# The last output block of each feed-forward down stage, and the layer norm behind it, by two halves of the tokens

## The diff under test

The eighth output block of a down stage is formed for tokens 0..287 and then for tokens 288..575, and the mean products of the first half stand among the second half's products. Adding to `x`, sums, squares, statistics, normalisation, the mixing for r and its split into high and low parts go by half blocks, in the order first half, second half. r's first two slabs take both slabs per half block, with no lag between them. The final transposes go by tiles 0 and 1, then tiles 2 and 3 with the sample tokens. Semaphore counts follow; two loads of the sink values signal another semaphore, for which TensorE waits in the setup.

```diff
-            def mixed_product(name, before={}, between={}, release=None, lag=0):
+            def mixed_product(name, before={}, between={}, release=None, by_halves=False):
                 ph = PH[name]
-                if lag:
+                if by_halves:
                     for m in range(2):
                         pe.wait_ge(raw_free, m + ph.n0 + 3)
                         pe.wait_ge(acc_free, m + ph.m0 + 1)
-                    for k in range(KB + lag):
-                        for m, km_ in ((0, k), (1, k - lag)):
-                            if 0 <= km_ < KB:
-                                slab(m, m, ph.kb, xh, xl, 0, True, True, name, ks=(km_,))
-                for m in range(2 if lag else 0, ph.slabs):
+                    for b, t0 in halves:
+                        for k in range(KB):
+                            pe.wait_ge(op_ready, KB * (OP[name] + b) + k + 1)
+                            for m in range(2):
+                                high, low_ = xh[:, k, t0:t0 + TH], xl[:, k, t0:t0 + TH]
+                                mm(ps[:, 2 * m + b, 0:TH], wh[:, m, k, :], high, start=(k == 0), stop=False)
+                                mm(ps[:, 2 * m + b, 0:TH], wh[:, m, k, :], low_, start=False, stop=False)
+                                out = mm(ps[:, 2 * m + b, 0:TH], wl[:, m, k, :], high, start=False, stop=(k == KB - 1))
+                                if b == 1 and k == KB - 1:
+                                    out.then_inc(wslot_free, 1)
+                for m in range(2 if by_halves else 0, ph.slabs):
...
+                def last_output():
+                    pe.wait_ge(acc_free, down.m1)
+                    for b, t0 in halves:
+                        for s in range(2):
+                            if b == 0:
+                                pe.wait_ge(raw_free, down.n1 + s + 1)
+                            for k in range(KMAX):
+                                own = s * KMAX + k
+                                high, low_ = hh[:, own, t0:t0 + TH], hidden_of(own)[:, t0:t0 + TH]
+                                mm(ps[:, 2 + b, 0:TH], wh[:, s, k, :], high, start=(own == 0), stop=False)
+                                mm(ps[:, 2 + b, 0:TH], wh[:, s, k, :], low_, start=False, stop=False)
+                                out = mm(ps[:, 2 + b, 0:TH], wl[:, s, k, :], high, start=False, stop=(own == FB - 1))
+                                if b == 1 and s == 0 and k == 7:
+                                    norm_half(2 * i_ffn + 1, 0)
+                            if b == 1:
+                                out.then_inc(wslot_free, 1)
+                            elif s == 1:
+                                out.then_inc(ev("half_done"), 1)
...
-                with nc.tensor.Fori(1, KB // 2) as i:
+                with nc.tensor.Fori(1, KB // 2 - 1) as i:
                     two_outputs(i)
+                one_output(KB - 2)
+                last_output()
...
+            def norm_half(i_ln, b):
+                pe.wait_ge(ev("ln_acc"), LN_BASE[i_ln] + LN_ACC[1] + 2 * b)
+                for src, bank in ((0, 4), (1, 6)):
+                    mm(ps[:, bank + b, 0:TH], const("mean"), half(lnw[:, src, :], b), start=True, stop=True).then_inc(ev("ln_mean"), 1)
...
-            norm(1)
+            norm_half(1, 1)
...
-            norm(3)
-            pe.wait_ge(ev("ln_var"), 4)
...
+            norm_half(3, 1)
...
+            pe.wait_ge(acc_free, PH["dn1"].m1 + 2)
+            for j in range(KB):
+                pe.wait_ge(ev("ln_x"), KB * LN_PART[3] + j + 1)
+                tiles_turned(j, (0, 1))
+            pe.wait_ge(ev("ln_var"), LN_PART[3] + 2)
+            for j in range(KB):
+                for _ in range(3):
+                    mm(ps[:, 7, 3 * P:4 * P], const("mean"), ident, start=True, stop=True)
+                pe.wait_ge(ev("ln_x"), KB * (LN_PART[3] + 1) + j + 1)
+                tiles_turned(j, (2, 3))
+                if j == KH - 1:
+                    pe.wait_ge(ev("y_taken"), 1)
+                    for before in range(KH - 1):
+                        samples_turned(before)
+                if j >= KH - 1:
+                    samples_turned(j)
```

ScalarE's order in the norm (`mt4` is the mixing buffer as four half blocks; a unit `u` is block `u % 8` of half `u // 8`):

```diff
+                square(0)
+                if i_ln == 1:
+                    split_high(following(ph.name), 0, 0)
+                deviation(0)
+                normed(0)
+                normed(1)
+                square(1)
+                normed(2)
+                if i_ln == 1:
+                    split_high(following(ph.name), 1, 1)
+                normed(3)
+                if i_ln == 1:
+                    act.wait_ge(wslot_free, ph.n1 + 2)
+                    mixed_own(0)
+                    mixed_own(1)
+                for u in range(4, 2 * KB + (4 if i_ln == 1 else 0)):
+                    if u == 6:
+                        deviation(1)
+                    if u < 2 * KB:
+                        normed(u)
+                    if i_ln == 1:
+                        mixed_part(u - 4)
+                        if u - 2 < 2 * KB:
+                            mixed_own(u - 2)
+                    elif u == KB + 2:
+                        tile_out(0)
```

VectorE's order in the norm:

```diff
+                last_added(0)
+                last_sum(0)
+                last_squares(0)
+                half_mean_and_variance(0)
+                for u in range(6):
+                    less_mean(u)
+                scaled(0)
+                scaled(1)
+                last_added(1)
+                last_sum(1)
+                less_mean(6)
+                scaled(2)
+                last_squares(1)
+                less_mean(7)
+                scaled(3)
+                for u in range(4, 2 * KB + (6 if i_ln == 1 else 0)):
+                    if u == 5:
+                        half_mean_and_variance(1)
+                    if u < 2 * KB:
+                        scaled(u)
+                    if KB <= u + 3 < 2 * KB:
+                        less_mean(u + 3)
+                    if i_ln == 1:
+                        if u - 4 < 2 * KB:
+                            shifted(u - 4)
+                        if u >= 6:
+                            mixed_low(u - 6)
```

More of the change, by code:

```diff
@@ L475, in two, with half @@
             return ap.rearrange("p a (h n) -> p (a h) n", h=2)
+        def half(ap, b):
+            return ap[..., b * TH:(b + 1) * TH]
         def acc(a):
@@ L534, in build_program @@
         SLOTS = NPAIR + 4
-        LN_ACC = 2 * (KB + 1)
+        LN_PART = (0, 1, 3, 4)
+        LN_BASE = (0, 18, 39, 57)
+        SQ_BASE = (0, 8, 17, 25)
+        HALF_ADDED = 2 * KB + 1
+        LN_ACC = (2 * (KB + 1), 2 * KB + 3)
         TURNED = 16 * 4
         outs_stored = [0]
-        OP = {"x0": 0, "f0": 1, "r": 2, "k": 3, "v": 4, "z": 5, "f1": 6}
+        OP = {"x0": 0, "f0": 1, "r": 2, "k": 4, "v": 5, "z": 6, "f1": 7}
         GIVEN = {"wo": 0, "r": KB - 1, "k": 2 * (KB - 1), "ro": 3 * (KB - 1)}
@@ L1081, in ffn, with one_output @@
                 pe.wait_ge(up_free, up.g0 + PLAIN + 2)
+                def one_output(i):
+                    pe.wait_ge(acc_free, i + down.m0 + 1)
+                    for s in range(2):
+                        pe.wait_ge(raw_free, 2 * i + down.n0 + s + 3)
+                        slab(i % 2, s, KMAX, hh, h_a, s * KMAX, s == 0, s == 1)
+                def last_output():
+                    pe.wait_ge(acc_free, down.m1)
+                    for b, t0 in halves:
+                        for s in range(2):
+                            if b == 0:
[12 more added lines that the diff above has]
+                                out.then_inc(ev("half_done"), 1)
                 def two_outputs(i, hidden=None):
@@ L1114, in _ @@
             out.then_inc(ev("xT"), 1)
-            pe.wait_ge(ev("b_in"), 32)
+            pe.wait_ge(ev("b_in"), 64)
             mm(ps[0:HEADS, 6, 0:TOEP], relb[0:NBUCKET + 1, :], onehot[:],
@@ L1270, in lora_wa_in @@
                 return lambda k: lora_wa(2 * (m - 2) + k // 4) if k % 4 == 3 else None
-            mixed_product("r", lag=KB // 2, before={6: shift_rows}, between={m: lora_wa_in(m) for m in range(2, 6)}, release=ev("given_up"))
+            mixed_product("r", by_halves=True, before={6: shift_rows}, between={m: lora_wa_in(m) for m in range(2, 6)}, release=ev("given_up"))
             mixed_product("k", between={0: lora_g}, release=ev("given_up"))
@@ L1704, in _, with tiles_turned @@
             ffn(1)
-            norm(3)
-            pe.wait_ge(ev("ln_var"), 4)
[L1707 to L1714, removed]
+            norm_half(3, 1)
+            def tiles_turned(j, pair):
+                for t in pair:
                     out = nc.tensor.transpose(ps[:, 2 * t + j // 4, (j % 4) * P:(j % 4 + 1) * P], x[:, j, t * P:(t + 1) * P], ident)
@@ L1717, in _, with samples_turned @@
                         out.then_inc(ev("y_mm"), 1)
-            pe.wait_ge(ev("y_taken"), 1)
-            for j in range(KB):
-                out = nc.tensor.transpose(ps[0:NS, j // 4, (j % 4) * P:(j % 4 + 1) * P], x[:, j, SEQ:T], ident)
```

(115 more changed lines are left out.)

42 lines of the change are left out of this document (21 added, 21 removed).

## What the kernel has to compute

```python
def layer_norm(x, g, b):
    xf = x.astype(jnp.float32)
    mu = xf.mean(-1, keepdims=True)
    var = jnp.square(xf - mu).mean(-1, keepdims=True)
    return ((xf - mu) * lax.rsqrt(var + LN_EPS) * g + b).astype(x.dtype)

def rwkv7_time_mix(x, x_prev, ...):
    xx = jnp.concatenate([x_prev[:, None], x[:, :-1]], axis=1) - x
    xr, xw, xk, xv, xa, xg = (x + xx * mix[c] for c in range(6))
    r = xr @ w_rkv[0]
    k = xk @ w_rkv[1]
    v = xv @ w_rkv[2]
    ...

def swiglu(x, w_gu, w_down):
    gu = x @ w_gu
    return (jax.nn.silu(gu[..., :D_FF]) * gu[..., D_FF:]) @ w_down

        x = layer_norm(ALPHA * x + h, P['ln_g'][i, 0], P['ln_b'][i, 0])
        x = layer_norm(ALPHA * x + swiglu(x, P['ffn_w_gu'][i], P['ffn_w_down'][i]),
                       P['ln_g'][i, 1], P['ln_b'][i, 1])
```

## Baseline

| what | value |
|---|---|
| time, median of 3 runs | 1721.49 us (1720.25 to 1723.04) |
| the profiled execution's own time | 1719.57 us |
| its span | 1717.7 us |
| TensorE busy | 1587.2 us (92%) |
| VectorE busy | 1006.5 us (59%) |
| ScalarE busy | 724.4 us (42%) |
| GpSimd busy | 398.2 us (23%) |
| TensorE's share of the chain that ended last | 81% |
| 630.60 to 649.20: TensorE busy, granted clock | 4.26 us, 0.58 |
| 649.20 to 671.50: TensorE busy, granted clock | 17.09 us, 0.66 |
| 1688.60 to 1717.70: TensorE busy, granted clock | 17.06 us, 0.85 |

### Its profile

One profiled execution on the slowest core, in us unless ns is written; L12 is line 12 of the kernel. 1 busy time (PEld: TensorE's weight loads), 2 busy tenths in 40 slices (PEclk: granted clock), 3 DMA queues, 4 the chain that ended last, 5 costly groups with the idle time before them and its releaser, 6 DMA issues.

```text
span 1717.7 us, 44382 instructions
## 1 busy us (share of the span) xinstructions
PE 1587.2 (92%) x19184; PEld 1465.8 (85%) x19184; DVE 1006.5 (59%) x1429; ACT 724.4 (42%) x1259; POOL 398.2 (23%) x242
## 2 busy tenths in 40 slices
PE   6989999999999977999978898888999999999997
PEld 6976999999999976889857666666799999999996
DVE  2146688887862337533265566553478887776234
ACT  3258254454541224233354555543434455553122
POOL 3336420000033321223422223221341000003330
PEclk9999999999999987999967989999999999999998
DMA  6710233233232223312211111111322333332221
GB/s 193 200 35 8 79 120 105 81 98 99 74 99 74 80 66 90 111 51 75 70 20 33 30 29 29 35 30 23 118 86 76 97 93 98 87 89 73 85 67 55
DMA packets 286338, 131.58 MB, mean 77 GB/s; under 512 B 99323, under 2 KB 283180, under 8 KB 286004
## 3 DMA queue, kind: packets, MB, share of 16 engines
q1 hardware_dynamic: 281794, 121.67, 25.4%
q10 hardware_dynamic: 4370, 7.34, 1.2%
HBM read 116.86 MB, written 12.64 MB: 75 GB/s over the span
## 4 chain that ended last, share of the span: by engine, by line
PE 81%; DVE 7%; ACT 5%; issue 5%; DMA 1%; POOL 1%; SPq 0%; DVEq 0%; ACTq 0%; POOLq 0%
PE ps L954 43%; PE ps L1040 19%; PE ps L1348 2%; PE ps L1338 2%; PE ps L1302 1%; PE ps L1461 1%; ACT S L2054 1%; PE ps L1256 1%; DVE xl_all L2481 1%; PE ps L1097 1%; DVE mf L2896 1%; PE ps L1440 1%; DMA cst<-in_constants 1%; DVE h_a L2705 1%; PE ps L1384 1%
## 5 line engine op out<-in xcount | busy, mean ns | idle before, releaser
L782 POOL TENSOR_TENSOR wl<-raw,wh 128x1024 fp32r<-128x1024 f32 (+1 forms) x92 | 265.0, 2882 | 958.8 <-ACT wh L1734 951.5
L1734 ACT CAST wh<-raw 128x1024 fp32r<-128x1024 f32 (+1 forms) x112 | 127.7, 1142 | 444.9 <-PE ps L954 436.5
L954 PE MATMUL ps<-xh_all,wh 128*128 128x288 f32 (+1 forms) x1152 | 257.0, 305 | 27.9 <-DVE xl_all L2557 14.9
L954 PE MATMUL ps<-xh_all,wl 128*128 128x288 f32 (+1 forms) x1152 | 251.1, 300 | 0.0
L954 PE MATMUL ps<-xl_all,wh 128*128 128x288 f32 (+1 forms) x1152 | 250.1, 298 | 0.0
L954 PEld LDWEIGHTS ps<-xh_all,wh 128*128 128x128 f32 x1152 | 189.6, 192 | 39.9 <-issue 16.7
L1040 PE MATMUL ps<-xo,wa 128*128 128x288 f32 x1432 | 215.0, 295 | 1.2 <-ACT lnw L1910 1.2
L1040 PEld LDWEIGHTS ps<-xo,wa 128*128 128x128 f32 x1432 | 200.0, 188 | 1.6 <-issue 1.6
L954 PEld LDWEIGHTS ps<-xl_all,wh 128*128 128x128 f32 x1152 | 188.3, 192 | 0.0
L954 PEld LDWEIGHTS ps<-xh_all,wl 128*128 128x128 f32 x1152 | 187.7, 191 | 0.0
L1040 PE MATMUL ps<-xo,we 128*128 128x288 f32 x1024 | 154.9, 295 | 2.9 <-ACT lnw L1904 2.5
(11 more groups left out here) (442 smaller groups left out, 2899.4 us busy)
## 6 DMA issues: line engine op xcount, KB each, us to landing
raw<-in_ffn_w_down SPq DMA_DIRECT2D x32, 704.0 KB, 4.2
raw<-in_ffn_w_gu SPq DMA_DIRECT2D x28, 512.0 KB, 3.7
raw<-in_rwkv_w_rkv SPq DMA_DIRECT2D x24, 512.0 KB, 3.5
we_f<-in_ffn_w_gu SPq DMA_DIRECT2D x34, 256.0 KB, 3.2
wa_f<-in_ffn_w_gu SPq DMA_DIRECT2D x32, 256.0 KB, 3.2
lnw<-in_ffn_w_gu SPq DMA_DIRECT2D x28, 256.0 KB, 3.9
lnr<-in_ffn_w_gu SPq DMA_DIRECT2D x26, 256.0 KB, 2.9
raw<-in_attn_w_qkv SPq DMA_DIRECT2D x24, 256.0 KB, 3.4
```

The lines of the kernel that those rows point to most:

```text
L782: nc.gpsimd.tensor_tensor(wl[:, s, 0:ph.kb, :], raw[:, s, 0:ph.kb, :], wh[:, s, 0:ph.kb, :].bitcast(F32), ALU.subtract).then_inc(raw_free, 1)
L954: out = mm(ps[:, 2 * a + b, 0:n], w[:, s, k, :], o[:, k, b, 0:n] if wide else (hidden_of(k0 + k) if o is h_a else o[:, k0 + k, :])[:, t0:t ...
L1734: nc.scalar.copy(wh[:, s, 0:ph.kb, :], raw[:, s, 0:ph.kb, :]).then_inc(hi_done, 1)
```

## On the chip

The edit saved 0.57% of the run time.

The changed kernel took 1713.16 us (median of 8 runs, 1709.34 to 1718.55), the kernel before 1721.34 us (median of 8, 1716.94 to 1731.78). The medians differ by 8.2 us; the ratio of the two sets of runs is 0.9943, with a 95% interval of 0.9926 to 0.9960: faster by 0.57%, or 9.8 us. The profiled execution took 1713.00 us, with a span of 1711.2 us.

The account below looks back on a forecast made before the run. Where the change acts, TensorE was taken to wait for a serial layer norm chain through VectorE and ScalarE. 6 us gained by r's third slab and 6 us at the end make 12 us: 1709.5 us, range 1704.5 to 1715.5.

Parts of the forecast that it names:

- r's first product and last operand: After the first down stage: r's first product at about 642, its last operand at about 661.5, 5 us earlier.
- The third slab's start: In r: TensorE idles some 3.9 us, then the third slab starts near 667 rather than 673.4, 6 us gained.
- counter-case: Half-wide work and waits cancel the overlap, VectorE stalls behind GpSimd, clock falls: about 1726 us; chance of slower 0.05.
- the mis-sized term: At the kernel's end: VectorE's narrow operations end near 1702.5, copies near 1706, store about 1706.7, 6 us gained.

## Looking back

### Why the prediction was right, and where its terms were off

**The main cause.** The change made the kernel faster, by 8.2 us by the medians and 9.8 us by the ratio of the runs (0.9943, 0.9926 to 0.9960), because the first half's part of the layer norm runs while TensorE forms the second half of the last output. Measured in one profile of each kernel between fixed marks, the stage from the first down stage's last weight split into r's third slab went from 62.04 to 57.39 us, and the tail from 46.61 to 42.76 us. With the half-wide operations kept, but the first half's addition, statistics and normalisation made to wait for the end of the last output, the two stages took 63.64 and 46.98 us: the whole gain of both stages was gone. With only the mean products put behind the last product, and the addition and sums left under it, most of it was gone (60.96 and 45.54 us).

**A clock for both kernels.** The profile of the kernel after was already 2.75 us early when the down stage's last weight split began (611.79 against 614.54), ahead of the layer norm that the change moves; at the tail's start it was 2.65 us early. Times "on the old clock" below are times of the kernel after with these differences added, so that they can be set beside the kernel before and the forecast.

**r's first product and last operand: the forecast times came, one of them from a misread row.** The forecast was 642 and 661.5. They came at 640.09 and 658.69, on the old clock 642.8 and 661.4. The half-wide VectorE operations follow each other every 0.37 us, as estimated from 0.67 us at full width. But the forecast set 661.5 against 666.53, as the last operand of the kernel before. That is when TensorE got the seventh of eight; VectorE ended the eighth at 667.32. Like for like the gain at the last operand is 5.9 us, not 5.

**The third slab's start: right in sum, wrong in parts.** The forecast was an idle stretch of some 3.9 us, a start near 667 rather than 673.4, and 6 us gained: 5 at the last operand, the rest because r's second slab no longer lags the first. TensorE waited 3.79 us for GpSimd, and the slab started at 664.43, or 667.2 on the old clock, against 673.10: 5.9 us earlier. All of that was already gained at the last operand. From VectorE's end of it to the third slab's start it is 5.74 us without the lag and was 5.78 us with it. Nor did the lagging slab run at a lowered clock at first, as the forecast said: from 666.53 to 673.10 the granted clock was 1.00. Two errors of about a microsecond cancelled.

**What the idle stretch costs behind it: left out of the sum.** Only 4.65 us arrived at the next mark, the small product behind four of the slab's blocks, since the slab's first 24 products took 4.75 us, against 3.48 us before (673.10 to 676.58). The granted clock was 1.00 ahead of the idle stretch, 0.52 in the 3.1 us behind it (nearly all of it at the lower level, 1.2 GHz), and 1.00 again after that. With four constant products in the idle stretch, the clock stayed at 1.00 and the 24 products took 3.37 us. The Trainium skill's page "TensorE: Matmul & The Clock Gate", section "Why this matters for your kernels", asks that TensorE be given no such gaps between bursts of products; this trace agrees, and 1.4 us is what it cost. The prediction had named a fall of the clock only in its counter-case, not in the sum.

**The tail: the mis-sized term.** The forecast was that VectorE's narrow operations end near 1702.5, the copies near 1706, and the samples' store is issued near 1706.7 instead of 1712.77, for 6 us. VectorE did end there (1699.08, or 1701.7 on the old clock), and ScalarE's last normalised block was ready at 1700.29. But the last copies ended only at 1706.73, or 1709.4 on the old clock, and the store was issued at 1706.81, or 1709.5; the tail's gain was 3.85 us. The step that failed is that VectorE's work would set the copies' time. TensorE's queue set it: its last transposes came at 1704.50, 4.2 us behind ScalarE's last block, where they had come 0.8 us behind it before. Between 1695.57 and 1704.8 TensorE had 24 constant products, 6.4 us, among the transposes of tiles 2 and 3 (the sum of their start-to-start times), partly at a lowered clock (0.72 from 1696 to 1700). Without these products the last copies began 2.8 us earlier and the tail took 39.88 us, though the granted clock was 0.50. The same tail code, in the kernel with the filled stretch and a clock of 1.00 from 1695 to 1700, took 41.54 us; so about 1.2 us of the miss is the course of the clock in that one execution, as far as one profile of each can tell.

**The sum.** 12 us were forecast; 8.2 us by the medians, 9.8 by the ratio and 8.5 by the two stages were measured. The predicted 1709.5 us stands beside 1713.16, inside the stated range of 1704.5 to 1715.5. The two missing terms, 1.4 us for the clock behind the idle stretch and 2.2 us in the tail, account for the distance by stages (12 to 8.5 us).

**The counter-case did not come.** It was that half-wide operations cost as much as the overlap brings, and that VectorE stalls behind GpSimd's splits. The stall came: six subtractions that take 2.29 us when GpSimd is idle took 4.48 us while it split r's first slab from 626.26 to 628.91. But it fell into the time in which TensorE still formed the second half. VectorE added that half at 629.89, 0.46 us behind the last product's end; in the tail, where GpSimd is idle, it did so 0.04 us behind it (1687.56). So some 0.4 us of the stall's 2.2 reached the chain. The Trainium skill's page "SBUF — State Buffer", section "Who interferes with whom", says that a VectorE operation with two operands in SBUF and a GpSimd operation that reads SBUF contend for a port that one of them holds alone; the 2.2 us here fit it, and so do 1.84 us for a 0.46 us operation that met the same split in the kernel with the whole first half held back.

**What stays open.** By the ratios, the times of the change and of the two kernels with the overlap undone are 1.3 to 5 us lower, against the kernel before, than the two stages explain (intervals of the ratios are about 3 us to each side). For the kernel with the whole first half held back the time alone (1719.02 us, ratio 0.9982, 0.9961 to 1.0004) doesn't decide whether a gain is left. Stretches that none of the experiments touch vary by 6 and 11 us from profile to profile, so this remainder was not found in any one place. And no run gave r's slabs their lag back under the half blocks, so whether that would save the idle stretch is not shown.

### What to carry to other kernels

Where a reduction over all of a product's outputs must be finished before the next product can start, form the last output in two parts and run the reduction and the first normalised blocks of one part under the other; the gain is what really moves under the products, and by the profiles it vanishes when only the granularity changes. Then look at what the earlier operands run into next: here the last weight slab, which the first part needs sooner (0.40 us of waiting), a weight slot that both slabs gave back at once (3.79 us), and TensorE's own queue, whose last transposes had come 0.8 us behind their operands while these were late, and came 4.2 us behind them when they were early. In a short tail that TensorE's queue sets, products that only keep its clock up can cost more than the lower clock does: here the tail took 42.76 and 41.54 us with them and 39.88 us without.

### What the runs showed of the hardware that was not expected

One idle stretch of 3.8 us on TensorE, between stretches at a granted clock of 1.00, was followed by 3.1 us at 0.52; with products in the stretch the clock stayed at 1.00. In all four profiles with the stretch the next 24 products took 4.70 to 4.90 us, against 3.37 us with it filled. In the tail, dropping 24 constant products put the clock at 0.50 (1695 to 1700.8) and still brought the end 2.9 us nearer. And kernels with the same code differed by 6 us (611.79 to 617.82) up to the first down stage's last weight split, and by 11 us between r's third slab and the second down stage (988.53 to 999.26), more than the whole gain: two spans could not have been compared without marks inside.
